# A two-block network on one core: pooling products laid into the first attention steps, output products begun on the pool features

## The diff under test

The window means 0 and 1 are made ahead of attention's step 0, means 2 and 3 and group products 0 and 1 in step 0, group products 2 and 3 in step 1. They use banks 6 and 7 (means) and 2 and 3 (group products), the scaled results of groups 0 and 1 are written by VectorE and those of 2 and 3 by ScalarE, and the means lie in the norm parameters' tile, so that the load of those parameters waits for the last group product. The attention loop on TensorE ends a step sooner: the last value product moves behind the first 8 output products, which take features 4 to 7 first and 0 to 3 after. `mix_out` waits for each column half's weights apart, and in layer 1 for each feature tile apart. The router's weights of layer 0 are made ahead of the last value's copy.

```diff
--- before.py
+++ after.py
@@ -439,7 +439,7 @@
 
         sc = Scratch()
         m0 = dict(mix=sc.take(2048, KD), pt=sc.take(1024, TT), q=sc.take(1024, 4), k=sc.take(512), v=sc.take(512, 4))
-        m0["pooled"] = Scratch(sc.top).take(1024, 4)
+        m0["pooled"] = ln_t[:, 0:1024].rearrange("p (g t) -> p g t", g=4)
         m0.update(prob=sc.take(1024, 2), prob_t=sc.take(1024, 2), stat=sc.take(64))
         parts = (small_t[:, 640:1152], sc.take(512))
         assert sc.top <= EXTRA, sc.top
@@ -734,10 +734,17 @@
                 A(bufs["sd"][0:rows, 0:n], bank(2)[0:rows, 0:n], ACT.Sqrt, scale=1.0 / width,
                   bias=T1(eps)[0:rows]).then_inc(*Sn.up("sd", u))
 
+            def pool_mean(g):
+
+                act.wait_ge(*S("pool_pe").at("mean", g))
+                A(m0["pooled"][:, g], bank(6 + g % 2, T), ACT.Copy).then_inc(*S("pool_act").up("mean", g))
+
             def attention0():
                 Sa, Sp, Sv = S("att_act"), S("att_pe"), S("att_dve")
                 st = m0["stat"]
                 c = 0
+                pool_mean(0)
+                pool_mean(1)
                 for w_ in range(10):
                     if w_ < 8:
                         for hh in range(2):
@@ -747,6 +754,13 @@
                                 act.wait_ge(*Sp.at("turned", 0, v - 2))
                             A(m0["prob"][:, hh], bank(4 + hh), ACT.Exp, scale=0.125, bias=st[:, v:v + 1],
                               accum_out=st[:, 32 + v:33 + v]).then_inc(*Sa.up("exp", 0, v))
+                    if w_ == 0:
+                        pool_mean(2)
+                        pool_mean(3)
+                        for g in range(2, 4):
+                            act.wait_ge(*S("pool_pe").at("out", g))
+                            A(m0["mix"][:, 4 + g], bank(3 - g % 2, T), ACT.Copy, scale=PC("pool_scale", g)
+                              ).then_inc(*S("pool_act").up("out", g))
                     if w_ < len(MOD_STEPS):
                         for _ in range(MOD_STEPS[w_]):
                             mod_part(*MOD_GROUPS["attention"][c])
@@ -1047,9 +1061,6 @@
             for c in MOD_GROUPS["mixer"]:
                 mod_part(*c)
             attention0()
-            for g in range(4):
-                act.wait_ge(*S("pool_pe").at("mean", g))
-                A(m0["pooled"][:, g], bank(4 + g % 2, T), ACT.Copy).then_inc(*S("pool_act").up("mean", g))
             router_norm(0)
             ffn(0)
 
@@ -1230,12 +1241,31 @@
             def attention0():
                 Sa, Sp, Sv = S("att_act"), S("att_pe"), S("att_dve")
                 chunks = MOD_GROUPS["attention"]
+                Sl, Sla, Slv = S("pool_pe"), S("pool_act"), S("pool_dve")
+                band = T2("band").rearrange("p (a g t) -> p a g t", a=TT, g=4)
+                wg = small_t[:, 0:512].rearrange("p (g d) -> p g d", g=4)
+
+                def pool_mean(g):
+
+                    for a in range(TT):
+                        mm = M(bank(6 + g % 2, T), m0["pt"][:, a, g * P:(g + 1) * P], band[:, a, g], start=a == 0, stop=a == 1)
+                    mm.then_inc(*Sl.up("mean", g))
+
+                def pool_weights(g):
+
+                    pe.wait_ge(*Sla.at("mean", g))
+                    if g >= 2:
+                        pe.wait_ge(*Slv.at("out", g - 2))
+                    M(bank(3 - g % 2, T), wg[:, g], m0["pooled"][:, g], start=True, stop=True).then_inc(*Sl.up("out", g))
+
                 pe.wait_ge(*S("norm_dve").at("out", ("first", 2)))
+                pe.wait_ge(*S("turn_dve").at("pool_in", 1))
+                pool_mean(0)
+                pool_mean(1)
                 mod_fold(*MOD_GROUPS["mixer"][1])
-                pe.wait_ge(*S("turn_dve").at("pool_in", 1))
                 pe.wait_ge(*S("mod_dve").at("gate", *MOD_GROUPS["mixer"][1]))
                 c = 0
-                for w_ in range(10):
+                for w_ in range(9):
                     if w_ < 8:
                         j, a = w_ // 2, w_ % 2
                         for hh in range(2):
@@ -1245,9 +1275,20 @@
                             o = 64 * hh
                             M(bank(4 + hh), m0["q"][o:o + 64, j, a * P:(a + 1) * P], m0["k"][o:o + 64],
                               start=True, stop=True).then_inc(*Sp.up("score", 0, 2 * w_ + hh))
+                    if w_ == 1:
+                        pool_weights(2)
+                        pool_weights(3)
                     if w_ < len(MOD_STEPS):
                         mod_chunk(*chunks[c])
                         c += 1
+                    if w_ == 0:
+                        pe.wait_ge(*loaded("small"))
+                        pool_weights(0)
+                        pool_mean(2)
+                        pool_weights(1)
+                        pool_mean(3)
+                    if w_ == 1:
+                        pe.wait_ge(*Sla.at("out", 3))
                     if 1 <= w_ <= 8:
                         for hh in range(2):
                             v = 2 * (w_ - 1) + hh
@@ -1265,52 +1306,41 @@
                     if w_ == len(MOD_STEPS) - 1:
                         mod_fold(*chunks[-1])
                     if w_ >= 2:
-                        v = w_ - 2
-                        if v >= 1:
-                            pe.wait_ge(*Sv.at("value", 0, v - 1))
-                        for hh in range(2):
-                            pe.wait_ge(*Sa.at("prob_t", 0, 2 * v + hh))
-                        for i in range(4):
-                            for hh in range(2):
-                                o = 64 * hh
-                                mm = M(bank(7)[o:o + 64, 0:P], m0["v"][:, i, o:o + 64],
-                                       m0["prob_t"][:, hh, i * P:(i + 1) * P], start=i == 0, stop=i == 3)
-                        mm.then_inc(*Sp.up("value", 0, v))
-
-            def pool0():
-
-                Sp = S("pool_pe")
-                band = T2("band").rearrange("p (a g t) -> p a g t", a=TT, g=4)
-                pe.wait_ge(*loaded("small"))
-                wg = small_t[:, 0:512].rearrange("p (g d) -> p g d", g=4)
-
-                def weights(g):
-                    pe.wait_ge(*S("pool_act").at("mean", g))
-                    if g >= 1:
-                        pe.wait_ge(*S("pool_dve").at("out", g - 1))
-                    M(bank(6, T), wg[:, g], m0["pooled"][:, g], start=True, stop=True).then_inc(*Sp.up("out", g))
-
-                for g in range(4):
-                    if g >= 2:
-                        pe.wait_ge(*S("pool_act").at("mean", g - 2))
-                    for a in range(TT):
-                        mm = M(bank(4 + g % 2, T), m0["pt"][:, a, g * P:(g + 1) * P], band[:, a, g],
-                               start=a == 0, stop=a == 1)
-                    mm.then_inc(*Sp.up("mean", g))
-                    if g >= 1:
-                        weights(g - 1)
-                weights(3)
-
-            def mix_out(l, mix, *ready):
-
-                for r in ready:
-                    pe.wait_ge(*r)
-                for j in range(2):
-                    pe.wait_ge(*has_landed(("mix_out", l, j)))
+                        value0(w_ - 2)
+
+            def value0(v):
+
+                Sa, Sp, Sv = S("att_act"), S("att_pe"), S("att_dve")
+                if v >= 1:
+                    pe.wait_ge(*Sv.at("value", 0, v - 1))
+                for hh in range(2):
+                    pe.wait_ge(*Sa.at("prob_t", 0, 2 * v + hh))
+                for i in range(4):
+                    for hh in range(2):
+                        o = 64 * hh
+                        mm = M(bank(7)[o:o + 64, 0:P], m0["v"][:, i, o:o + 64],
+                               m0["prob_t"][:, hh, i * P:(i + 1) * P], start=i == 0, stop=i == 3)
+                mm.then_inc(*Sp.up("value", 0, v))
+
+            def mix_out(l, mix):
+
                 for a in range(TT):
                     for j in range(2):
                         key = ("mix_out", l, j)
-                        mm = project(bank(2 * a + j), lambda k: mix[:, k, a * P:(a + 1) * P], lambda k: slot(key)[:, k])
+                        if a == 0:
+                            pe.wait_ge(*has_landed(key))
+                        if (l, a, j) == (0, 0, 1):
+                            value0(7)
+                            pe.wait_ge(*S("mod_dve").at("columns", 1, 1))
+                        if (l, a, j) == (0, 1, 0):
+                            pe.wait_ge(*S("att_dve").at("value", 0, 7))
+                        for i in range(KD):
+                            k = i if l else (i + 4) % KD
+                            if (l, a, j, k) == (0, 0, 0, 3):
+                                pe.wait_ge(*S("att_dve").at("value", 0, 6))
+                            if (l, a, j) == (1, 0, 0):
+                                pe.wait_ge(*S("conv_dve").at("mix", max(k, 1)))
+                            mm = M(bank(2 * a + j), mix[:, k, a * P:(a + 1) * P], slot(key)[:, k], start=i == 0, stop=i == KD - 1)
                         if a:
```

(27 more changed lines are left out.)

## The computation

```python
def _pool_branch(p, w_grp, p_scale):          # p: (1, 256, 512), 4 groups of 128, windows 2, 4, 8, 16
    ...
        means.append((seg[:, hi] - seg[:, lo]) / cnt)
    pooled = (jnp.concatenate(means, axis=-1) - pf).astype(p.dtype)
    pooled = pooled.reshape(b, l, N_POOL_GROUPS, POOL_GROUP_DIM)
    out = jnp.einsum('blgc,gcd->blgd', pooled, w_grp).reshape(b, l, POOL_WIDTH)
    return out * p_scale

def _attn_pool_mixer(u_lat, u_ctx, cos, sin, w_in, q_g, k_g, w_grp, p_scale, w_out, ctx_out):
    ...
    a_lat = _blocked_attention(q, k_all, v_all)
    y_lat = jnp.concatenate([a_lat, _pool_branch(p, w_grp, p_scale)], axis=-1) @ w_out
    ...
```

## Where the time went without the edit

| | us |
|---|---|
| time before, median of 3 | 2146.87 (2146.05 to 2153.55) |
| the profiled execution, its own time | 2155.03 |
| its span in the trace | 2153.2 |
| TensorE busy | 1745.2 (81%) |
| VectorE busy | 562.3 (26%) |
| ScalarE busy | 354.1 (16%) |
| DMA over the span | 586.72 MB, mean 272 GB/s |

### Its profile

The page is one execution under the profiler, slowest core; times in us unless marked ns, Lnnn a source line. Parts: engine busy times, 40 slices in busy tenths (PEclk is TensorE's granted clock), DMA queues, the critical chain, the costliest instruction groups (busy, mean ns, idle before and its releaser), DMA issues. The chain is left out here.

```text
span 2153.2 us, 26488 instructions
## 1 busy us (share of the span) xinstructions
PE 1745.2 (81%) x11748; PEld 1018.6 (47%) x11748; DVE 562.3 (26%) x1119; ACT 354.1 (16%) x711; POOL 63.7 (3%) x77
## 2 busy tenths in 40 slices
PE   6898666666569986656565699999999999999999
PEld 4444121212128731212111187776578678775785
DVE  1434010100026540101000224423453152423532
ACT  1231000000000010000000013423430132223310
POOL 0000000000000000000000001100000010100000
PEclk8998887878879986878888799999999999999999
DMA  9997999999999879999999922221323232113230
GB/s 404 386 381 291 427 427 427 427 428 427 428 428 384 335 298 422 428 428 428 428 428 427 402 103 94 103 71 52 154 79 141 103 123 99 51 64 126 109 108 30
DMA packets 43952, 586.72 MB, mean 272 GB/s; under 512 B 4960, under 2 KB 5088, under 8 KB 8128
## 3 DMA queue, kind: packets, MB, share of 16 engines
q1 hardware_dynamic: 41184, 575.12, 64.9%
q0 software_dynamic: 2224, 8.48, 1.0%
q10 hardware_dynamic: 432, 1.44, 0.2%
HBM read 583.97 MB, written 1.05 MB: 272 GB/s over the span
## 5 line engine op out<-in xcount | busy, mean ns | idle before, releaser
L1400 PE MATMUL ps<-arena 128*32 128x512 f32 x1536 | 249.0, 780 | 160.2 <-DMA arena<-in_experts 157.9
L1400 PE MATMUL ps<-ring,arena 128*32 128x512 f32 x1504 | 235.6, 757 | 138.9 <-DMA ring<-in_experts 136.4
L1161 PE MATMUL ps<-arena,ring 128*128 128x256 f32 (+3 forms) x1344 | 260.0, 355 | 9.2 <-DVE arena L1992 2.6
L1161 PEld LDWEIGHTS ps<-arena,ring 128*128 128x128 f32 (+2 forms) x1344 | 225.8, 193 | 41.4 <-ACT arena L719 6.1
L1400 PEld LDWEIGHTS ps<-arena 128*32 128x32 f32 x1536 | 49.2, 126 | 319.0 <-DMA arena<-in_experts 177.7
L1507 PE MATMUL ps<-arena,ring 128*128 128x256 f32 x768 | 190.8, 393 | 0.1
L1400 PEld LDWEIGHTS ps<-ring,arena 128*32 128x32 f32 x1504 | 47.7, 124 | 296.8 <-DMA ring<-in_experts 164.2
L1507 PEld LDWEIGHTS ps<-arena,ring 128*128 128x128 f32 x768 | 141.9, 192 | 30.9 <-issue 11.0
L1530 PE MATMUL ps<-arena,ring 128*128 128x256 f32 x640 | 153.0, 390 | 0.0
L1530 PEld LDWEIGHTS ps<-arena,ring 128*128 128x128 f32 x640 | 122.3, 194 | 31.6 <-issue 15.4
L2289 DVE TENSOR_TENSOR arena<-ps,gate 128x512 f32<-128x512 f32 x16 | 10.3, 686 | 308.9 <-PE ps L1400 308.9
(11 more groups left out here) (372 smaller groups left out, 1840.8 us busy)
## 6 DMA issues: line engine op xcount, KB each, us to landing
arena<-in_experts SPq DMA_DIRECT2D x96, 2048.0 KB, 35.9
ring<-in_experts SPq DMA_DIRECT2D x94, 2048.0 KB, 36.2
ring<-in_stream SPq DMA_DIRECT2D x61, 2048.0 KB, 8.6
arena<-in_stream SPq DMA_DIRECT2D x14, 2048.0 KB, 22.1
ring<-in_stream SPq DMA_DIRECT2D x2, 1728.0 KB, 7.2
arena<-in_stream SPq DMA_DIRECT2D x2, 1024.0 KB, 26.3
gate<-in_b_mod POOLq DMA_DIRECT2D x4, 512.0 KB, 10.5
ln<-in_experts SPq DMA_DIRECT2D x2, 1024.0 KB, 6.5
```

Of the source, the lines that this page charges most:

```text
L1161: mm = M(dst, lhs(k), rhs(k), start=k == 0, stop=k == n - 1)
L1400: mm = M(bank(b + half)[32 * e:32 * e + 32], x[:, k, 32 * e:32 * e + 32], wk(e, half), start=k == 0, stop=k == KD - 1, tile_position=(0, 3 ...
```

## On the chip

The kernel needs nearly the same time, 0.34% less.

The changed kernel took 2141.87 us (median of 10 runs, 2138.97 to 2144.99), against 2146.89 us for the kernel before on the same chip (median of 10, 2145.23 to 2153.55). The ratio is 0.9966, with a 95% interval of 0.9958 to 0.9975: a small gain, of 5.0 us by the medians and 7.3 by the ratio (0.0034 x 2147; its interval is 5.4 to 9.0 us, and the medians' figure lies just under it). The profiled execution of the changed kernel took 2144.92 us, with a span of 2142.9.

The account below looks back on a forecast made before the run. Up to about 1,200 us the weight stream was taken to bound the kernel. Layer 0's 5.2 us and layer 1's 1.51 summed to 6.7 us, or 2140.2; the forecast was 2140.5 us, between 2136 and 2147.

Parts of the forecast that it names:

- The main cause: Weight stream during layer 0's output products: it stands still, and ending them sooner reaches the kernel's end one for one.
- The order of the output products: Layer 0: output products begin right behind value product 6, only the 1.1 us last value product between; 8.7 us sooner.
- The delay of attention: Layer 0's attention lengthened by moved pooling: 0.5 us ahead of step 0, 2.0 in step 0, 1.0 in step 1; 3.5 in all.
- The worth of layer 0: Layer 0's output products: 8.7 us sooner less 3.5 us of attention delay gives 5.2 us.
- Layer 1's waits: Layer 1's first output products: waiting tile by tile takes away the 1.51 us wait for the last convolved tile.
- both shifts: Layer 0's 5.2 us and layer 1's removed 1.51 us wait, summed to 6.7 us at the kernel's end.
- The strongest way to a slower end: ScalarE handovers in steps 0 and 1 each a microsecond dearer, second network's first stage at lower clock: 2149 us; slower 0.03.

## Review

### Why the prediction was right

**The main cause.** The weight stream stands still while layer 0's output products run, because every slot is full until the first of them gives its slot back; the change gives it back 5.6 us sooner in the traces (165.34 us in place of 170.95), of which 5.4 are the change's own and 0.25 were there already before any moved work. That a shift reaches the end whole was shown by putting 20.7 us of extra products ahead of the output products: the first slot came back 21.65 us later, the first network ended 21.41 us later, and the time was 21.0 us longer by the ratios. For shifts of 2 to 5 us the single traces do not show it; there it rests on the times ("What the time contains"). Ahead of that slot SyncE waited 33.4 us for layer 0's output products before and 24.7 us after, and 45.3 with the extra products. The kernel went from 2146.89 to 2141.87 us, a ratio of 0.9966 (0.9958 to 0.9975).

**The order of the output products.** The prediction had the output products begin right behind the value product of unit 6, with 1.1 us for the last value product between. The trace has them at 143.00 us, at once behind value product 6, and 1.09 us for the last. With the last value product put back ahead of them, idles of 1.34 and 0.47 us returned, and the way from value product 6 to the first slot grew from 23.37 to 25.09 us: 1.7 of the 5.4 us.

**The delay of attention.** The prediction allowed 0.5 us ahead of step 0, 2.0 in step 0 and 1.0 in step 1, 3.5 in all. Step 0's scores came at 89.38 for 88.78 (0.6 later), step 1's at 95.08 for 93.03 (1.45 more), and value product 6 at 141.97 for 138.90: 3.07 later in all. Counted from the modulation products that both kernels make at about 84 us, the delays are 0.85, 1.45 and, in all, 3.32 us. So 6.5 us of pooling products cost 3.3 us, where 3.5 were allowed; the rest fell into idle time, and the copies between the products no longer stopped TensorE. With the pooling block left behind the loop and all else changed, the first slot came back at 168.66 us, by the same count 3.7 us later than with the change.

**The worth of layer 0.** Forecast 5.2 us, measured 5.36 at the first slot, counted from the products at 84 us: 3.7 by the pooling laid into the steps and 1.7 by the new order.

**Layer 1's waits.** Forecast 1.5 us, measured 1.78: from the load issued as the convolution's last products end to the first slot given back are 20.82 us with tile waits, 22.60 without, in the kernel before and in the changed kernel with only that wait put back.

**The term that was left out.** The prediction had both shifts reach the end whole and put nothing for the clock in between. The two shifts add to 7.1 us, but the profiled execution's first network ended only 4.8 us sooner by the same count (5.06 as the traces stand: the scaling behind layer 1's last expert products began at 1220.38 us for 1225.44). Of the missing 2.3 us, 1.35 are in layer 0's router: TensorE's granted clock was 0.62 of full speed from 175 to 180 us, and the 32 products of 16 columns took 4.99 us where they had taken 3.64 at full clock. In layer 1 the same products took 4.07 us for 3.64, and after each router the first load that the experts' products released came another 0.3 us late. TensorE had been busy without a break through the output products, and then had small products and short waits. In layer 0 the code does not fix this: with the same program up to layer 1, another kernel's router took 3.64 us, and the way from the first slot to the next load was 15.12 us there, 15.11 before the change, and 16.46 with it. In layer 1 that is open: the router's products took 4.04 to 4.10 us in all four kernels with pooling laid into the steps and 3.64 in the two without, with one trace of each. The Trainium skill, in TensorE: Matmul & The Clock Gate, Part 1, describes the clock as granted by how busy the engine has lately been, with 1.2 and 2.4 GHz as its levels; the rows agree in that the clock fell to half only once the long products were over. Why it fell sooner in one execution than in another is open; it was not tried.

**What the time contains.** One trace does not tell a shift of 2 to 4 us at the end of the first network. With the last value product ahead of the output products that end came at 1220.11 us, with the pooling block behind the loop at 1220.11, and with layer 1's wait put back at 1216.12, against 1220.38 with the change, though the first slots were 1.7 and 3.7 us later and layer 1's way 1.8 us longer. The stretches between, with the same weights to stream, took 565.7 to 568.7 us (layer 0's first slot to the load ahead of layer 1's) and 462.8 to 465.5 (layer 1's first slot to the scaling) in the six traces. The times of ten runs each keep the order: by the ratios these three kernels are 4.1, 4.5 and 1.5 us slower than the changed one, and the kernel before 7.3. The intervals of the first two begin where the changed kernel's ends (0.9974 and 0.9976, against 0.9975), while that of layer 1's wait overlaps it (0.9961 to 0.9986). So the times bear out that shifts of this size in layer 0 reach the end, not their exact sizes, and leave layer 1's 1.8 us shown only at its slot.

The profiled span was 10.3 us shorter, 5.06 of them in the first network. The second network, whose code is untouched, took 927.8 us before and 922.5 after from that scaling to the end. In the 20 us behind the scaling the granted clock was 0.60 before and 0.74 after, and 0.97 and 1.00 in the next 60. In the four further kernels that part took 919.8 to 922.5 us. The 5.3 us therefore most likely belong to the one execution before that was profiled (its time, 2155.03 us, lay above the ten runs beside the changed kernel) and not to the change, though no second trace of the kernel before was taken. The 7.3 us by the ratio, with an interval of 5.4 to 9.0, agree with the 7.1 that the first slots show in the two layers; the 5.0 by the medians are less than that, and nearer to the profiled first network.

**Beside the forecast.** The time, 2141.87 us, lay 1.4 us above the forecast of 2140.5 (the sum gave 2140.2). That it lay so near is partly luck: the gain is 5.0 us by the medians and 7.3 by the ratio, and the forecast's 6.4 lies between them. The strongest way to a slower end, that each handover to ScalarE would cost a microsecond more and the second network's first stage would run at a lower clock, did not happen: step 2's scores began 3.0 us later by the count from 84 us, of the 3.5 allowed, and the clock behind the first network was higher. A small piece of it did: step 4's scores waited 0.56 us for ScalarE's exponentials, where they had waited 0.23.

### What to carry to other kernels

Where a stream is the limit, ask where it stands still, and which product gives back the slot that it waits for; here only work ahead of that product was worth moving, and a shift of 21 us there arrived whole. Work that waits on copies between its products can go into idle time of another chain; here half of it was free. Judge a change of a few microseconds by the moments of fixed events in several traces, from a common event on, since the clock moved a router stage by up to 1.35 us from one execution to the next, and whole layers differed by up to 3 us.

### What the runs showed of the hardware

- A float32 product of 128x512 stands in the trace as two records and takes 0.86 us (48 records, 20.7 us for 24 products). A count of records read as a count of products halves the price; this was my error in sizing an experiment.
- The same 32 products of 16 columns took 3.64 us in four router stages of layer 0 and 4.95 and 4.99 us in two others, at a clock that had fallen before they were done. Beside the 5.4 us gained, a loss of 1.35 is no small thing, and with the same code up to that point it was there in one execution and not in another.
